# Input columns laid without gaps between tiles in SBUF, in a fused decoder layer on eight cores

### What does this kernel compute?

```python
def merge_and_ffn(x, oa, ob, ga, gb, w_oa, w_ob, w_out, ln1_g, ln1_b, w_ffn_in, w_ffn_out, ln2_g, ln2_b):
    pa = oa.reshape(b, s, A_OUT_W) @ w_oa
    pb = ob @ w_ob
    mix = (jax.nn.sigmoid(ga) * pa + jax.nn.sigmoid(gb) * pb) @ w_out
    h = layer_norm(ALPHA * x + mix, ln1_g, ln1_b)
    gate, up = jnp.split(h @ w_ffn_in, 2, axis=-1)
    f = (jax.nn.silu(gate) * up) @ w_ffn_out
    return layer_norm(ALPHA * h + f, ln2_g, ln2_b)

def reference(...):
    # for the prompt, and again for the new positions with their caches
    qa, ka, va, qb, kb, vb, ga, gb = in_proj(xp, w_in[l])     # x @ w_in, split by columns
    oa, _ = banded_attention(qa, ka, va, A_WINDOW - 1, 1, rel_bias, 0, sink)
    ...
    o, lse = dilated_attention_prompt(qb[:, :, g], kb[:, :, g], vb[:, :, g], win, dil, ...)   # 3 groups
    ob = combine_dilations(outs, lses)
    xp_next = merge_and_ffn(xp, oa, ob, ga, gb, *ffn_args)
    # also returned: the last k/v rows of every mixer, and the shifted cache windows
```

### Which lines change?

The four tiles of a load stand without padding between them, 260 columns each, in one of four parts of `XA`. Source and destination of a load are then one run of 1040 numbers in each of 128 partitions. The padding is left at the end of each part alone, 28 columns. Where a product takes 64 columns from a tile, the last 28 are now the first columns of the next tile, which fill rows of the result that nothing reads. `XQ`'s zeros come from a memset of its own, and its second copy takes 4 columns a tile in place of 32.

```diff
--- before.py
+++ after.py
@@ -45,6 +45,7 @@
 OWN = SEQ // CORES
 T = OWN + DS
 M = 64
+XW = SEQ + DS
 W = 512
 RING = 6
 CHUNK = 2048
@@ -227,7 +228,7 @@
         stage = cursor[0]
 
 
-        XA = place("XA", [P, KT, SEQ + 32])
+        XA = place("XA", [P, 4, 4 * XW + 32 - DS])
         NAT = place("NAT", [P, 6, W])
         V1N = place("V1N", [P, 2, W])
         K1N = place("K1N", [P, 2, W])
@@ -314,6 +315,10 @@
         dve_step = sem("dve_step")
 
 
+        def xa_cols(kt, first, last):
+
+            return XA[:, kt // 4, XW * (kt % 4) + first:XW * (kt % 4) + last]
+
         def landed(c):
 
             return 16 * sum(KEPT_IN.get(n, 1) for n in range(c + 1) if SLOT[n] == SLOT[c])
@@ -373,11 +378,11 @@
                     if kv:
                         sp.dma_start(kept(c)[NG:P, g], a["cv23"][g, 0:1]).then_inc(raw_in[SLOT[c]], 16)
 
-            xa = a["xa"].rearrange("(m k) (q s) t e -> m (k q) (s t) e", k=2, s=2)
+            xa = a["xa"].rearrange("(m k) (q s) t e -> m (k q) (s t e)", k=2, s=2)
             for c in range(CHUNKS):
                 if c < 8 and c % 2 == 0:
                     m = c // 2
-                    sp.dma_start(XA[:, 4 * m:4 * m + 4, 0:SEQ + DS], xa[m]).then_inc(xa_in[m], 16)
+                    sp.dma_start(XA[:, m, 0:4 * XW], xa[m]).then_inc(xa_in[m], 16)
                 if c >= RING:
                     last = FREED[c - RING]
                     sp.wait_ge(chunk_used, last + 1)
@@ -591,12 +596,14 @@
 
             nc.vector.memset(EPSC[:, :], EPS)
 
-            link(nc.vector.memset(XA[:, :, SEQ + DS:SEQ + 32], 0.0))
+            nc.vector.memset(XQ[:, :, T:M], 0.0)
+            nc.vector.memset(XA[:, :, 4 * XW:4 * XW + 32 - DS], 0.0)
             for k in range(4):
                 kt = slice(4 * k, 4 * k + 4)
                 dve.wait_ge(xa_in[k], 16)
-                nc.vector.tensor_copy(XQ[:, kt, 0:OWN], XA[:, kt, SEQ - OWN:SEQ][:, :, ::-1])
-                nc.vector.tensor_copy(XQ[:, kt, OWN:M], XA[:, kt, SEQ:SEQ + 32]).then_inc(xq_done, 1)
+                columns4 = XA[:, k, 0:4 * XW].rearrange("p (k e) -> p k e", k=4)
+                nc.vector.tensor_copy(XQ[:, kt, 0:OWN], columns4[:, :, SEQ - OWN:SEQ][:, :, ::-1])
+                nc.vector.tensor_copy(XQ[:, kt, OWN:T], columns4[:, :, SEQ:XW]).then_inc(xq_done, 1)
 
 
             dve.wait_ge(tz_pe, 1)
@@ -1032,18 +1039,18 @@
                 for j in range(4):
                     kt, start, stop = 4 * k + j, k + j == 0, k + j == 6
                     w0, w1 = w4[:, j, 0:n0], w4[:, j, n0:n0 + W]
-                    own = {"k": XA[:, kt, SEQ - OWN:SEQ + 32], "q": XQ[:, kt, :]}
+                    own = {"k": xa_cols(kt, SEQ - OWN, SEQ + 32), "q": XQ[:, kt, :]}
                     mm(sums[low, 0:n0], own[kind0], w0, start, stop)
                     ins = mm(sums[high, :], own[kind1], w1, start, stop)
                     if c == C_KEYS + 1 and j == 0:
                         ins.then_inc(chunk_used, 1)
                     if g == G_V2K2:
-                        mm(bank[2][low, :], XA[:, kt, SEQ - 2 * OWN:SEQ], w0, start, stop)
-                        ins = mm(bank[2][high, :], XA[:, kt, SEQ - 2 * OWN:SEQ], w1, start, stop)
+                        mm(bank[2][low, :], xa_cols(kt, SEQ - 2 * OWN, SEQ), w0, start, stop)
+                        ins = mm(bank[2][high, :], xa_cols(kt, SEQ - 2 * OWN, SEQ), w1, start, stop)
                     elif g in (G_V1Q1, G_Q2K1, G_KVQA):
                         first, w = {G_V1Q1: (2, w0), G_Q2K1: (4, w1), G_KVQA: (3, w0)}[g]
                         for n in range(2):
-                            ins = mm(bank[first + n][:, 0:w.shape[-1]], XA[:, kt, P * n:P * n + P], w, start, stop)
+                            ins = mm(bank[first + n][:, 0:w.shape[-1]], xa_cols(kt, P * n, P * n + P), w, start, stop)
                     if j == 3:
                         ins.then_inc(chunk_used, 1)
                     if j % 2 and (g, 2 * k + j // 2) in between:
```

### What did one profiled run look like?

The page is one execution under the profiler, slowest core; times in us unless marked ns, Lnnn a source line. Parts: engine busy times, 40 slices in busy tenths (PEclk is TensorE's granted clock), DMA queues, the critical chain, the costliest instruction groups (busy, mean ns, idle before and its releaser), DMA issues.

```text
span 836.0 us, 6208 instructions; the slowest of 8 cores (827.2 to 836.0 us)
## 1 busy us (share of the span) xinstructions
PE 694.1 (83%) x2772; PEld 251.4 (30%) x2772; DVE 58.5 (7%) x167; ACT 39.9 (5%) x78; POOL 48.7 (6%) x106
## 2 busy tenths in 40 slices
PE   2999999896999999976967877678877778688776
PEld 0233333232444557322322222222222223222222
DVE  0010000010005110000020000000000000000002
ACT  0002000000002100000101100000000000000000
POOL 2038000000003001000000000000000000000000
PEclk9999999999999785999989988877778989877877
DMA  8999999999999999999999999999999999999994
GB/s 250 329 324 346 337 342 334 310 314 316 340 235 345 307 278 286 309 311 327 339 340 338 345 346 347 343 346 342 337 341 343 345 349 344 347 346 338 336 337 158
DMA packets 31222, 270.57 MB, mean 324 GB/s; under 512 B 8084, under 2 KB 10287, under 8 KB 14664
## 3 DMA queue, kind: packets, MB, share of 16 engines
q1 hardware_dynamic: 22972, 256.29, 92.6%
q0 software_dynamic: 3968, 12.30, 4.5%
q10 hardware_dynamic: 4256, 1.59, 0.8%
HBM read 264.23 MB, written 11.98 MB: 330 GB/s over the span
## 4 chain that ended last, share of the span: by engine, by line
DMA 58%; PE 39%; DVE 2%; issue 0%; POOL 0%; SPq 0%
PE bank L809 38%; DMA raw<-in_w_f 38%; DMA raw<-in_w_pairs 8%; DMA raw<-in_w_out 8%; DMA out_new_c<-raw 3%; PE bank L812 1%; DVE U L786 0%; DVE X L793 0%; DVE STATS L775 0%; DVE KT L702 0%; DVE Y L793 0%; POOL out_new_c L453 0%; DVE SA L686 0%; SPq L380 0%; POOL out_new_c L445 0%
## 5 line engine op out<-in xcount | busy, mean ns | idle before, releaser
L809 PE MATMUL bank<-raw,X1T 128*64 128x512 f32 x704 | 193.8, 702 | 56.6 <-DMA raw<-in_w_f 56.5
L809 PE MATMUL bank<-raw,XA 128*64 128x512 f32 (+3 forms) x480 | 166.8, 576 | 19.1 <-DMA raw<-in_w_pairs 19.1
L809 PE MATMUL bank<-raw,XQ 128*64 128x512 f32 x416 | 132.9, 650 | 7.2 <-DMA raw<-in_w_pairs 7.2
L809 PE MATMUL bank<-raw,HT 128*64 128x512 f32 x352 | 102.5, 735 | 29.1 <-DMA raw<-in_w_f 29.1
L809 PEld LDWEIGHTS bank<-raw,X1T 128*64 128x64 f32 x704 | 53.3, 156 | 187.9 <-issue 98.8
L809 PEld LDWEIGHTS bank<-raw,XA 128*64 128x64 f32 (+1 forms) x480 | 56.6, 160 | 119.1 <-issue 97.8
L809 PEld LDWEIGHTS bank<-raw,HT 128*64 128x64 f32 x352 | 33.1, 164 | 97.4 <-issue 97.4
L809 PEld LDWEIGHTS bank<-raw,XQ 128*64 128x64 f32 x416 | 32.9, 147 | 69.3 <-issue 59.2
L809 PE MATMUL bank<-raw,MIXT 128*64 128x512 f32 x128 | 31.9, 625 | 10.2 <-DMA raw<-in_w_out 10.2
L809 PE MATMUL bank<-raw,OAT 128*64 128x512 f32 x64 | 30.2, 625 | 4.5 <-DMA raw<-in_w_merge 4.5
L802 DVE TENSOR_TENSOR HP<-bank,SG 128x256 f32<-128x256 f32 x11 | 4.7, 424 | 262.6 <-ACT SG L569 262.6
(11 more groups left out here) (197 smaller groups left out, 244.6 us busy)
## 6 DMA issues: line engine op xcount, KB each, us to landing
raw<-in_w_f SPq DMA_DIRECT2D x64, 2048.0 KB, 32.2
raw<-in_w_pairs SPq DMA_DIRECT2D x20, 2048.0 KB, 26.1
raw<-in_w_gates SPq DMA_DIRECT2D x16, 2048.0 KB, 30.7
raw<-in_w_out SPq DMA_DIRECT2D x8, 2048.0 KB, 35.0
raw<-in_w_merge SPq DMA_DIRECT2D x6, 2048.0 KB, 30.0
raw<-in_w_kvqa SPq DMA_DIRECT2D x4, 1536.0 KB, 28.8
out_new_c<-in_c POOLq DMA_DIRECT2D x12, 384.0 KB, 8.6
raw<-in_c SPq DMA_DIRECT2D x4, 896.0 KB, 24.4
```

The lines of the kernel that those rows point to most:

```text
L809: return nc.tensor.matmul(out, lhsT, rhs, start=start, stop=stop, **kw)
```

### What were the times without the change?

| what | value |
|---|---|
| time, median of 3 | 834.94 us (834.15 to 837.31) |
| profiled execution: time / span | 837.84 us / 836.0 us |
| spans of the cores | 827.2 to 836.0 us |
| TensorE busy | 694.1 us, 83% of the span |
| VectorE / ScalarE / GpSimd busy | 7% / 5% / 6% |
| DMA traffic | 270.57 MB, 324 GB/s on average |
| chain that ended last | DMA 58%, TensorE 39% |

### What did the forecast say?

Loads were taken to set the pace where the change acts, TensorE soon after. Of 2.7 us saved, 0.7 us plus half of the other 2 us, 1.7 us, were kept, giving 833.2 us, range 829.0 to 838.0 us.

### What happened to the run time?

Run time stayed within half a per cent, up by 0.25%.

The changed kernel takes 838.17 us in the median of 22 executions, the kernel before, run beside it, 836.27 us: a ratio of 1.0025 with a 95% interval of 1.0013 to 1.0036. It is slower by about 2 us.

The account below looks back on a forecast made before the run.

Parts of the forecast that it names:

- The first product waits behind the first input load and starts earlier.: At the start, TensorE idles before 16.16 us behind the first input-column load; its start moves some 0.7 us forward, kept.
- Short runs cost the DMA engines up to 2.7 us that go away.: Up to 40 us, short runs in four input loads cost 3.6 us; three quarters, 2.7 us, go, an upper figure.
- 1.7 us of that are kept, as TensorE runs without a gap to 136 us and nothing else of the change lies on the path.: At the end, 0.7 us from the first load plus 1 us, half the rest, handed to load-bound stages behind 136 us.
- The way to slower would be a lower clock, to 840 us.: On TensorE's 326 us of chain, a denser start costs 0.02 of clock, about 7 us; over 0.5% slower had chance 0.10.

### Why was the prediction wrong?

The forecast was 833.2 us, 1.7 us below the 834.94 us of three executions of the kernel before. Measured were 838.17 us against 836.27 us over 22 executions each: 0.25% slower. The main cause, shown by runs: ScalarE issues two gathers of 4-byte runs near 40 us and copies TensorE's first sums only behind them. Long runs in the fourth input load hold it at these issues for 43.7 instead of 26.9 us (means of eight cores), and TensorE waits 5.9 to 7.5 us for the copy near 80 us. With the second gather's issue moved behind ScalarE's first two copies, and all else of the change kept, the kernel took 0.9998 times the time before (0.9985 to 1.0012), against 1.0025 (1.0013 to 1.0036) without the move. The same move on the kernel before changed nothing that could be measured (0.9992, 0.9980 to 1.0005).

- *The first product waits behind the first input load and starts earlier.* Right, and mis-sized: 0.7 us was forecast, and in the profiled executions the start went from 15.4 to 14.0 us in the mean of the eight cores, 1.4 us.
- *Short runs cost the DMA engines up to 2.7 us that go away.* Right in kind, and over-sized. By 80 us the engines had moved 25.2 MB before and 25.7 MB after in the mean of the eight cores. The 0.54 MB between them are 1.6 us at the 344 GB/s of the later stages.
- *1.7 us of that are kept, as TensorE runs without a gap to 136 us and nothing else of the change lies on the path.* This is the step that failed. The runs were counted as a cost to their own queue alone. They were also the turns by which another queue got on: while ScalarE was held, the weight queue sent 1100 packets before and 1103 after, and ScalarE's gather 985 and 986, but the weight queue's moved 8.86 MB in 27.4 us before and 14.51 MB in 44.0 us after. ScalarE had 7.4 us to spare ahead of its copy, on the slowest core, and 16.5 us were added. The packet counts and ScalarE's slack could both be read from the trace before; the forecast looked at TensorE, VectorE and the DMA total.
- *What TensorE's gap costs.* This was not in the forecast. Behind the wait TensorE's granted clock is 0.50 for some 5 us, so on the slowest core a wait of 7.0 us becomes 9.6 us: two weight loads that TensorE sets off one behind the other were issued 11.5 us apart before (79.53 and 91.06 us) and 21.1 us apart after (77.73 and 98.83 us). With buffers freed later the DMA engines get less done. From 80 to 170 us they moved 331.5 GB/s before and 309 GB/s after in the mean of the eight cores, some 2.0 MB less, at a DMA share of 1.00 and 0.97; the share fell by less than the bytes, and why is open. With the wait taken away it is 331.5 GB/s again. Later, from 400 to 800 us, the DMA share is 1.00, so not all of the lost bytes can be caught up: by 800 us 263.0 MB were moved before, 261.9 MB after, 263.5 MB with the wait taken away (means of eight cores). At 344 GB/s the 1.1 MB are an estimated 3 us; 0.25% of the time, some 2 us, reaches the end.
- *The way to slower would be a lower clock, to 840 us.* The direction came, the cause did not. With the issue moved, the granted clock of the executions compared was 0.909 in the mean of the cores and the time 0.9998 of before; with the fourth load alone in long runs it was 0.923, as in the kernel before beside it, and the time 1.0033. The one loss by clock that the traces tie to the change is the 5 us at 0.50 behind the wait.

The Trainium skill, "DMA: Bandwidth & Descriptors", section "Queues, rings and completion order", says that each DMA engine goes round between the queues it has work for, packet by packet. The trace agrees: from 67.3 to 120 us of the kernel before, the three queues at work sent 1181, 1184 and 1184 packets. By that rule a queue of 4-byte packets advances by the number, not the bytes, of the packets beside it, which the 985 and 986 packets of the two holds bear out.

The reverse runs bear out which load matters. With the fourth load alone back to short runs, ScalarE was held 27 to 29 us, TensorE had no wait for it, and the time was 1.0000 of before (0.9980 to 1.0020) (a first run of the same kernel gave 1.0128, 1.0107 to 1.0149, which did not come again). With the other three back and the fourth long, ScalarE was held 43 to 45 us and the time was 1.0033 (1.0013 to 1.0053). With all four short in the new layout the hold was 26 to 28 us and the wait was gone; the ratio of 1.0037 (1.0007 to 1.0067) rests in part on one execution of 847 us in seven, so a cost of the layout itself, of some 0.1%, is neither shown nor excluded.

What also stays open is the gain. With the issue moved, TensorE's start at 14.2 us (mean of eight cores, 15.4 before) and no wait for ScalarE behind it, the earlier start did not show in the time beyond its uncertainty (0.9998, and 1.0000 with the fourth load short). A layout cost of some 0.1%, about 1 us, would just hide it; no run separates the two.

### What carries over to other kernels?

Before merging a transfer's short runs into long ones, look at what shares the DMA engines with it in that stretch: here a queue of 4-byte packets got one turn for each packet of its neighbour (293 and 293 from 54 to 67.3 us), and larger packets made its turns rarer. The engine that issued the gather was held there for 27 us, and for 44 us after the merge, so put such an issue behind the engine's urgent work, and note how much slack that engine has before the change. Here that one move made the change harmless, and neither the merge nor the move brought a gain that could be measured.

### What did the runs show of the hardware?

- A DMA issue held ScalarE until a number of packets had gone, not for a time: 985, 986, 996 and 966 packets of its queue in four kernels, in 27.4, 44.0, 28.8 and 42.8 us.
- The same holds when the second gather is issued later. At 79.86 us in the changed kernel it took 3.39 us, and by its end 979 packets of the queue had gone; at 80.75 us in the kernel before 1263 had gone already, and it took 0.60 us. The first gather's issue took 0.67 to 0.68 us in both.
- SyncE was held as well. Before, one weight issue behind three input loads of 512 runs took 12.40 us; with 128 runs a load, the issue in the same place took 0.52 us, and all ten were out by 7.8 us.
- After a wait of 5.9 to 7.5 us TensorE's granted clock was 0.50 at first and 1.00 again by 89 to 92 us, on all eight cores of the changed kernel. In the kernels without the wait the clock stayed at 1.00 there.
